# Gate and up weights of two experts side by side in DRAM, refilled by one transfer

**Profiler page.** The page is one execution under the profiler, slowest core; times in us unless marked ns, Lnnn a source line. Parts: engine busy times, 40 slices in busy tenths (PEclk is TensorE's granted clock), DMA queues, the critical chain, the costliest instruction groups (busy, mean ns, idle before and its releaser), DMA issues.

```text
span 1222.0 us, 19901 instructions
## 1 busy us (share of the span) xinstructions
PE 1184.9 (97%) x8255; PEld 678.8 (56%) x8255; DVE 363.4 (30%) x746; ACT 257.6 (21%) x548; POOL 12.4 (1%) x23
## 2 busy tenths in 40 slices
PE   9999899999999999999899999999999999999995
PEld 4555464655556565556455655565556556555642
DVE  0576651212212121212143457121212212121213
ACT  1334321111112111111114542111111111111110
POOL 0000000000000000000000000000000000000000
PEclk9999999999999999999999999999999999999998
DMA  9736489999999999999991539999999999999995
GB/s 348 171 121 259 169 315 400 426 424 427 417 409 426 429 429 423 426 427 425 425 413 60 206 123 376 349 425 426 425 419 415 426 426 429 427 425 426 427 424 213
DMA packets 43484, 444.81 MB, mean 364 GB/s; under 512 B 4880, under 2 KB 9360, under 8 KB 15632
## 3 DMA queue, kind: packets, MB, share of 16 engines
q1 hardware_dynamic: 43408, 443.70, 88.1%
HBM read 442.63 MB, written 1.05 MB: 363 GB/s over the span
## 4 chain that ended last, share of the span: by engine, by line
PE 89%; DMA 5%; DVE 3%; issue 1%; ACT 1%; POOL 0%; DVEq 0%; SPq 0%
PE psum L908 35%; PE psum L928 18%; PE psum L971 5%; PE psum L846 5%; PE psum L1039 5%; DMA ring<-in_expert_w_up 4%; PE psum L728 4%; PE psum L620 2%; PE psum L942 2%; PE psum L767 2%; PE psum L1185 2%; PE psum L673 1%; PE psum L798 1%; PE psum L663 1%; PE psum L859 1%; PE psum L683 1%
## 5 line engine op out<-in xcount | busy, mean ns | idle before, releaser
L908 PE MATMUL psum<-ring,arena 128*64 128x256 f32 x3936 | 440.5, 379 | 7.9 <-DMA ring<-in_expert_w_up 5.2
L908 PEld LDWEIGHTS psum<-ring,arena 128*64 128x64 f32 x3936 | 291.0, 137 | 169.0 <-issue 31.3
L928 PE MATMUL psum<-ring,arena 128*64 128x512 f32 x1008 | 233.8, 598 | 0.9 <-ACT arena L1380 0.9
L1902 DVE TENSOR_TENSOR y_low<-psum,y_high 128x1024 fp32r<-128x1024 f32 x62 | 75.9, 1225 | 365.8 <-ACT y_high L1356 365.8
L928 PEld LDWEIGHTS psum<-ring,arena 128*64 128x64 f32 x1008 | 68.9, 136 | 133.0 <-issue 111.0
L1893 DVE SCALAR_TENSOR_TENSOR arena<-arena,psum 128x256 f32<-128x256 f32 x64 | 30.7, 480 | 302.6 <-PE psum L908 302.6
L1356 ACT CAST y_high<-psum 128x1024 fp32r<-128x1024 f32 x62 | 62.9, 1014 | 249.1 <-PE psum L928 234.5
L1380 ACT COPY arena<-psum 128x256 f32<-128x256 f32 x64 | 23.9, 374 | 254.6 <-PE psum L942 254.6
L846 PE MATMUL psum<-onehot,x_high 128*128 128x256 f32 x256 | 66.2, 298 | 0.0
L846 PE MATMUL psum<-onehot,x_low 128*128 128x256 f32 x256 | 63.5, 285 | 0.0
L971 PE MATMUL psum<-y_high,spread 32*128 32x512 f32 x496 | 62.9, 497 | 0.0
(11 more groups left out here) (253 smaller groups left out, 915.5 us busy)
## 6 DMA issues: line engine op xcount, KB each, us to landing
ring<-in_expert_w_down SPq DMA_DIRECT2D x60, 2048.0 KB, 16.8
ring<-in_expert_w_gate SPq DMA_DIRECT2D x58, 2048.0 KB, 16.8
ring<-in_expert_w_up SPq DMA_DIRECT2D x58, 2048.0 KB, 18.3
ring<-in_expert_w_up SPq DMA_DIRECT2D x8, 1024.0 KB, 10.3
ring<-in_expert_w_gate SPq DMA_DIRECT2D x6, 1024.0 KB, 8.7
ring<-in_expert_w_down SPq DMA_DIRECT2D x6, 1024.0 KB, 9.8
ring<-in_swa_nsa_w_in SPq DMA_DIRECT2D x2, 2096.0 KB, 17.7
ring<-in_swa_nsa_w_in SPq DMA_DIRECT2D x8, 512.0 KB, 8.8
```

The costliest lines, as they stand in the source:

```text
L908: mm = pe.matmul(BANK[2 + m][CAP * e:CAP * e + CAP, 0:DE], xg[:, c, 2 * j + e, :], w, start=c == 0, stop=c == KC - 1)
L928: mm = pe.matmul(PS[0][CAP * e:CAP * e + CAP, half * 512:(half + 1) * 512], ht[:, c, CAP * e:CAP * e + CAP], by_chunk(DOWN, kept_at(DOWN) ...
L1902: V.tensor_tensor(ylo, PS[0][:, :], yhi.bitcast(F32), ALU.subtract).then_inc(sem[f"yd_dve{L}"], 1)
```

**Starting point.**

| | before |
|---|---|
| median of 3 runs | 1224.14 us (1222.98 to 1224.26) |
| the profiled execution's own time | 1224.2 us |
| its span in the trace | 1222.0 us |
| granted TensorE clock, mean | 0.997 of full speed |
| TensorE matmul, busy | 1184.9 us (97%) |
| VectorE, ScalarE, busy | 363.4 us, 257.6 us |
| DMA over the span | 444.81 MB, 364 GB/s, 43484 packets |
| expert_w_gate, 2048 KB | x58, 16.8 us from issue to landing |
| expert_w_up, 2048 KB | x58, 18.3 us from issue to landing |
| expert_w_down, 2048 KB | x60, 16.8 us from issue to landing |

**Reference program.**

```python
def reference(x, ...):
    for layer in range(DEPTH):                       # 2
        h = _swa_nsa_mixer(...) if layer % 2 == 0 else _mla_mixer(...)
        x = _layer_norm(DEEPNORM_ALPHA * x + h, ln_mix_g[layer], ln_mix_b[layer])
        f = _moe(x, router_w[layer], ..., w_gate[layer], w_up[layer], w_down[layer], ...)
        x = _layer_norm(DEEPNORM_ALPHA * x + f, ln_ffn_g[layer], ln_ffn_b[layer])

# in _moe, for the tokens xb of expert e with weights w:
    h = jax.nn.silu(xb @ w_gate[e]) * (xb @ w_up[e])   # 1024 -> 256, twice
    out[tok] += (h @ w_down[e]) * w[:, None]           # 256 -> 1024
```

**Patch.** In DRAM the gate and up weights of a pair lie side by side: each of the 128 partitions has a row of 32 KB, 16 KB of gate and 16 KB of up, where there were two tensors with rows of 16 KB. A plain refill moves both by one transfer of 4 MB, issued behind the up sweep; it adds to the gate's semaphore, and TensorE no longer waits for up where that transfer brought it. Down is as before, and so are the special refills, apart from where they read.

```diff
-        WEIGHTS, ARRIVED = (e_gate, e_up, e_down), ("ga", "up", "dn")
+        WEIGHTS, ARRIVED = (e_gate_up, e_gate_up, e_down), ("ga", "up", "dn")
 
         def one_expert(m, L, e):
-            return WEIGHTS[m][L, e // 2, :, e % 2 * MAT:(e % 2 + 1) * MAT]
+            at = (2 * MAT if m == UP else 0) + e % 2 * MAT
+            return WEIGHTS[m][L, e // 2, :, at:at + MAT]
+
+        def load_gates_ups(sp, L, k, pair):
+            at = k * 2 * SLOT
+            sp.dma_start(ring[:, at:at + 4 * MAT], e_gate_up[L, bass.ds(pair, 1)].rearrange("a p n -> (a p) n"))\
+              .then_inc(sem[f"ga{k}_in{L}"], 16)
...
         def load_two(sp, L, m, k, pair):
             at = k * 2 * SLOT + 2 * m * MAT
-            sp.dma_start(ring[:, at:at + 2 * MAT], WEIGHTS[m][L, bass.ds(pair, 1)].rearrange("a p n -> (a p) n"))\
+            o = 2 * MAT if m == UP else 0
+            sp.dma_start(ring[:, at:at + 2 * MAT], WEIGHTS[m][L, bass.ds(pair, 1), :, o:o + 2 * MAT].rearrange("a p n -> (a p) n"))\
               .then_inc(sem[f"{ARRIVED[m]}{k}_in{L}"], 16)
...
                     alone = special if j == NPAIR - 1 else None
-                    sp.wait_ge(sem[f"gu_pe{L}"], (i * NPAIR + j) * 4 + 2)
                     if alone == "ahead":
+                        sp.wait_ge(sem[f"gu_pe{L}"], (i * NPAIR + j) * 4 + 2)
                         load_one(sp, L, GATE, j, 1, 2 * pair + 1)
-                    elif alone is None:
-                        load_two(sp, L, GATE, j, pair)
                     sp.wait_ge(sem[f"gu_pe{L}"], (i * NPAIR + j) * 4 + 4)
-                    if alone != "kept":
+                    if alone is None:
+                        load_gates_ups(sp, L, j, pair)
+                    elif alone != "kept":
                         load_two(sp, L, UP, j, pair)
...
             k, turn = j % NPAIR, i * (GP // NPAIR) + j // NPAIR
+            with_gates = part == "up" and not (isinstance(i, int) and i == 0 and (turn == 0 or k))
+            if with_gates:
+                return
             skipped = 16 if part != "dn" and k and (beyond or kept(i, j)) else 0
             pe.wait_ge(sem[f"{part}{k}_in{L}"], turn * 16 + FIRST[part][k] - skipped)
```

More of the change, by code:

```diff
@@ L135, in bass_hybrid_block @@
                       kv_norm, w_uq, w_ukv, w_out1, ln_mix_g, ln_mix_b, ln_ffn_g, ln_ffn_b,
-                      router_w, router_bias, e_gate, e_up, e_down, s_gate, s_up, s_down, const, moe_const, out):
+                      router_w, router_bias, e_gate_up, e_down, s_gate, s_up, s_down, const, moe_const, out):
     ctx = ExitStack()
@@ L2150 @@
         'mla_w_ukv', 'mla_w_out', 'ln_mix_g', 'ln_mix_b', 'ln_ffn_g', 'ln_ffn_b', 'router_w', 'router_bias',
-        'expert_w_gate', 'expert_w_up', 'expert_w_down', 'shared_w_gate', 'shared_w_up', 'shared_w_down']
+        'expert_w_gate_up', 'expert_w_down', 'shared_w_gate', 'shared_w_up', 'shared_w_down']
 def kernel(**inputs):
@@ L2164 @@
             a = mixture_constants()
+        elif name == "expert_w_gate_up":
+            pairs = [np.asarray(inputs[n]).reshape(2, NE // 2, 2, P, KC * DE).transpose(0, 1, 3, 2, 4).reshape(2, NE // 2, P, 2 * KC * DE)
+                     for n in ("expert_w_gate", "expert_w_up")]
+            a = np.ascontiguousarray(np.concatenate(pairs, axis=-1))
         else:
             a = np.ascontiguousarray(inputs[name])
-            if name in ("expert_w_gate", "expert_w_up", "expert_w_down"):
+            if name == "expert_w_down":
                 a = np.ascontiguousarray(a.reshape(2, NE // 2, 2, P, KC * DE).transpose(0, 1, 3, 2, 4)).reshape(2, NE // 2, P, 2 * KC * DE)
```

**Outcome.**

| | before | after |
|---|---|---|
| median | 1224.20 us (4 runs, 1222.98 to 1224.39) | 1237.76 us (4 runs, 1236.44 to 1238.24) |
| profiled execution / its span | 1224.2 / 1222.0 us | 1238.24 / 1236.1 us |
| granted clock, mean | 0.997 | 0.993 |

The account below looks back on a forecast made before the run. The prediction took the expert stage's weight stream, about 426 GB/s, and TensorE as nearly balanced, with the stream a little behind at the end. Its terms summed as 1224.1 + 7 + 5 - 2 = 1234 us, range 1226 to 1241.

Parts of the forecast that it names:

- Behind the last landing stand two sweeps instead of one, 7 us in all.: End of each layer's expert stage: the last pair's gate sweep also waits for the last landing, 3.5 us more per layer.
- The stream starts later at the first refill, 5 us in all.: First refill: gate leaves with up at 182.50 us instead of 177.21, putting 2.5 us per layer on the stream's end.
- In mid-layer others stand ahead of the gate refill and the engines don't run dry.: Mid-layer gate refills leave 3.3 us later, but transfers land 18.3 us after issue with 4.9 us of moving: queue stays filled.
- Half as many packets save half a per cent of the stream, 2 us.: Rows of 32 KB for two thirds of the bytes: fewer packets save 2 us over both layers.

**Why the prediction was right, and which of its steps were not.**

Forecast were 1234 us with 1226 to 1241; measured were 1237.8 us. The time lies in the range and the direction is right, but the cost is made of other terms than the sum: one of four was close, two were too small and one was missing.

The main cause of the 13.6 us is that the joined transfer of gate and up weights tells its arrival once and leaves once: a gate sweep (the 32 matmuls with the gate weights of a pair of experts) waits for the up weights as well, and the refill goes out only behind the up sweep. In the two traces (spans of 1236.1 and 1222.0 us, so 14.1 more) 8.5 us come from the longer sweeps behind the last landings of the two layers, 7.13 and 8.72 us for 3.67 each, and 6.2 us from the landings themselves, which come 2.5 and 3.7 us later counted from the start of each expert stage; the first stage began 0.6 us earlier.

Runs with parts of the change show how the parts act on each other. With the wait joined alone (a gate sweep waits for up too) the kernel took 1233.2 us, with the later issue alone (the gate refill sent only behind the up sweep) 1228.9, with both, but two transfers in rows of 16 KB, 1245.7: 9.1 and 4.9 us apart, 21.6 together, so 7.6 come from the two acting together. The one transfer of 4 MB in rows of 32 KB then gives 7.9 us back, to 1237.8. That is 9.1 + 4.9 + 7.6 - 7.9 = 13.7 us. The interval of each run is 2 us to either side, so the 7.6 is known to some 4 us. Whether the longer rows give the 7.9 or the one transfer instead of two was not tried apart.

- "Behind the last landing stand two sweeps instead of one, 7 us in all." The mechanism is as told: in the change 7.13 and 8.72 us stand behind the last landings of the two layers, where 3.67 stood. The size was short: they make 8.5 us in the change, and the joined wait alone costs 9.1. In that run, after a wait of 2.3 us for the landing, the granted clock was 0.66 in the 5 us behind it, between the levels of 2.4 and 1.2 GHz, and the two sweeps took 8.81 us instead of 7.1. The Trainium skill, "TensorE: Matmul & The Clock Gate", section "What's actually happening", says that "the default state is throttled, and activity releases the throttle"; the traces agree in direction, as the lower clock is seen at and behind such waits, but not behind each (another wait of 2.2 us was followed by 7.13 us).
- "The stream starts later at the first refill, 5 us in all." Close for the later issue alone, which cost 4.9 us. In layer 0 it lost 3.0 us of streaming at the start and got 1.2 back at a thin spot, which put the last landing 1.9 us later, counted from the start of the stage; in layer 1 it came 2.6 us later.
- "In mid-layer others stand ahead of the gate refill and the engines don't run dry." This step failed. It was read from a median time to landing, and the thinnest place decides: one expert's weights lie ready in another room, so the refill round for its pair moves only 1 MB. With the issue late alone it holds even there (404 GB/s where before had 437). With the joined wait on top TensorE itself waits for the landing at 309 us, does two sweeps, and only then sends the next refill; the queue has meanwhile run out (0.42 of the DMA engines' time busy from 315 to 318 us, for 0.92 before). In layer 0 that cost 2.2 us of streaming in the change and 5.0 us with rows of 16 KB; in layer 1 of the change it cost 2.6 us, and a second thin place 1.9 more. Such holes are the best account of the 7.6 us that the sum lacked; no run closed them alone. Putting the first refill back in its old place removed the late start but not this hole (19 GB/s from 315 to 318 us, and 2070 for 2102 GB/s over six stretches at that place of layer 1) and gave 3.5 us, so the hole is not a consequence of the late start.
- "Half as many packets save half a per cent of the stream, 2 us." The sign was right and the size was not: 7.9 us. The rate itself rose about as guessed, from 426 to 430 GB/s between 196 and 300 us and from 427 to 428 between 345 and 480. In layer 0 the larger part is indirect, as the two traces show it: with rows of 16 KB the weights for which TensorE waits at 309 us came 1.5 us later (312.06 for 310.52 us), the sweeps behind the wait took 8.81 us at a lower clock for 7.13, and the refill left 3.2 us later. Of the 6.4 us by which the last landing of layer 0 differs, 2.8 are the smaller hole at that same thin place and 1.8 another hole at 528 to 534 us that the change doesn't have in this layer; the remaining 1.8 fit the rate and the start. In layer 1 the last landing differs by 3.0 us, counted from the start of the stage, and the last two sweeps give 1.6 of them back (7.13 us for 8.72), so most of the 7.9 us arose in layer 0. The Trainium skill, "DMA: Bandwidth & Descriptors", section "Where 436 GB/s comes from", puts the ceiling of the fabric at 435 GB/s and the limit of the HBM side at about 358 GB/s per core, and says that the latter binds for transfers from HBM to SBUF. The trace differs there: these weights came from HBM at a mean of 426 to 430 GB/s, above the second figure and just below the first, so the measurement decides. By the first figure little was left to gain by rate.

That the forecast came within 4 us of the measured time is in good part luck, as the missing 7.6 us and the underrated 7.9 us cancel.

That the layout is not the cause is shown by the kernel with it alone, which took 1223.6 us against 1224.1. How much of the loss lies at the very end is shown by splitting the last refill of each layer alone: 1231.8 us, 5.9 less than the change. It isn't the whole 9.1, because the pair before the last then waits for its own joined landing at 597.4 us and sets the end. Not tried was a kernel that keeps the rows of 32 KB and mends the last refill, the first one and the thin place at once.

**What to carry to other kernels.**

Where a stream is nearly as slow as its consumer, joining two transfers costs at both ends: the first half is waited for as long as the second, and the slot is refilled only when the second half is free. Each cost 5 to 9 us here alone, and together they make a loop in which a wait for data delays the next request, and this loop empties the queue at its thinnest place. So judge the depth of a queue at the round where least is queued, not by the median time to landing, and leave the first and last refills of a stage in small pieces.

**What was not expected of the hardware.**

- Rows of 32 KB instead of 16 KB, with 35418 packets for 43484, moved the stream by 1% at most (430 for 426 GB/s between 196 and 300 us) on engines that both profiles show fully busy there (DMA share 1.01 in both).
- Waits of TensorE of only 2.0 to 2.4 us were followed in some cases by the lower clock: the 64 matmuls behind them took 8.72 to 8.81 us instead of 7.13, 1.6 to 1.7 us each time. In other cases waits of 2.2 to 2.6 us weren't, and what decides between them stays open.
